# The first two feed-forward tiles as seven block products of an x that is scaled after the products

### What does this kernel compute?

```python
def rmsnorm(x, g):
    xf = x.astype(F32)
    y = xf * lax.rsqrt(jnp.mean(xf * xf, axis=-1, keepdims=True) + EPS)
    return (y * g.astype(F32)).astype(x.dtype)

def swiglu(h, w_gate, w_up, w_down):
    return (jax.nn.silu(h @ w_gate) * (h @ w_up)) @ w_down

# in hybrid_layer: D_MODEL = 1024, D_FF = 2816, 1032 tokens on each core
    x = x + 0.5 * swiglu(rmsnorm(x, g_ffn1), w1_gate, w1_up, w1_down)
    ...
```

### What was edited?

Tiles 0 and 1 are computed by the seven block products too. `Bt` now holds x times its gain alone, so that the operands of the block products do not depend on the norm; per chunk, VectorE forms the operand sums as x lands. The norm factors are computed with tokens on partitions: 128-token columns of the squares are the weights of small fp32 matmuls against one column of ones (`token_sums`), ScalarE and VectorE turn three columns into factors, and a matmul against the identity spreads them over all partitions (`spread_factors`). The factors are multiplied onto gate and up in every one of the 22 tiles, with eight more VectorE operations of 258 columns per tile (two each on gate 0, silu 0, up 1 and gate 1). The fp32 pairs, their 2 MB of separately loaded weights and the special place of the first down stage go away; the first down stage now lies in tile 2, as in the later stages. GpSimd no longer forms the third sum. The order in which x and the weights are loaded changes.

```diff
-BLOCKS = [("down", 0, b) for b in range(4)] + [("up", f, p) for f in (2, 3) for p in range(7)]
-for it_ in range(1, FFN_ITERS - 1):
+TOKENS_AT = (0, P, CW - P)
+
+
+BLOCKS = [("up", f_, p) for f_ in range(2) for p in range(7)]
+for it_ in range(FFN_ITERS - 1):
...
+            for i in range(4):
+                sp_.dma_start(x[:, 0, 2 * i:2 * i + 2], xT[0, :, 2 * i:2 * i + 2]).then_inc(x_first[i], 16)
+            for c in range(1, NC):
+                for i in range(2):
+                    ks = slice(KT // 2 * i, KT // 2 * (i + 1))
+                    sp_.dma_start(x[:, c, ks], xT[c, :, ks]).then_inc(x_in[c][i], 16)
+                if c == 1:
+                    sp_.dma_start(raw[:, 0, 0:BLK], ffn1[0, :, 0:BLK]).then_inc(first_in, 16)
+                    sp_.dma_start(raw[:, 0, BLK:TILE16], ffn1[0, :, BLK:TILE16]).then_inc(raw_in[0], 16)
+            up_slab(1)
...
+            def token_sums(c):
+
+                if c > 0:
+                    pe.wait_ge(std_ready, c)
+                pe.wait_ge(*((halves_squared, 2) if c == 0 else (halves_added, 2 * c)))
+                slices = KT // 2 if c == 0 else KT // 4
+                for j, o in enumerate(TOKENS_AT):
                     for i in range(2):
-                        mm = pe.matmul(out, ones, sq8[:, m, i], start=(i == 0), stop=(i == 1))
-                else:
-                    pe.wait_ge(sq_added, 7 * (m - 2))
-                    mm = pe.matmul(out, ones, ssum[:, m % 2], start=True, stop=True)
+                        for k in range(slices):
+                            mm = pe.matmul(ps[:, 7, j:j + 1], sq4[:, (2 * c + i) % 3, k, o:o + P], ones[:, 0:1],
+                                           start=(i == k == 0), stop=(i == 1 and k == slices - 1))
                 mm.then_inc(sum_full, 1)
+
+            def spread_factors(c):
+
+                pe.wait_ge(rstd_ready, c + 1)
+                if c > 0:
+                    pe.wait_ge(factors_out, c)
+                for j, o in enumerate(TOKENS_AT):
+                    mm = pe.matmul(ps[:, 6, o:o + P], token_rstd[:, c, j:j + 1].to_broadcast([P, P]), ident, start=True, stop=True)
+                mm.then_inc(factors_full, 1)
...
-            def pair(q, sum_of=None, sum_at=3):
-
-                j, c = pair_of(q)
-                if q >= 3:
-                    pe.wait_ge(pair_free, q - 2)
-                for k in range(KT):
-                    if j == 0:
-                        pe.wait_ge(xg_ready, 8 * c + k + 1)
-                    if q < 2 and k % 2 == 0:
-                        pe.wait_ge(first_in[4 * q + k // 2], 16)
-                    if k == sum_at and sum_of is not None:
-                        norm_sum(sum_of)
-                    for half, full in ((0, gate_full), (1, up_full)):
-                        o = half * KT * P + k * P
-                        mm = pe.matmul(bank(gate_bank(q) + half, CW), w_first[j][:, o:o + P], xg[:, c, k, :], start=(k == 0), stop=(k == KT - 1))
-                        if k == KT - 1:
-                            mm.then_inc(full, 1)
...
-                    if f == 2:
-                        pe.wait_ge(*((t3_ready, h + 1) if p == P7 else (t_ready, T_READY[p, h])))
-                        if p == P1:
-                            pe.wait_ge(pair_free, 5)
-                        elif p == P5:
-                            pe.wait_ge(acc_free, 21 + h)
-                        elif p == P2:
-                            pe.wait_ge(pair_free, 6)
+                    if f == 0:
+                        pe.wait_ge(*((late_ready, LATE[p, h]) if (p, h) in LATE else (first_ready, 5 + h) if p == P1 else (total_ready, 2 * NC - (p == P5))))
...
+            token_sums(0)
+            pe.wait_ge(xg_ready, 2 * KT)
             for _ in range(WARM):
                 pe.matmul(bank(6, 2 * P), ones, con[:, 0:2 * P], start=True, stop=True)
-
-            pair(0)
-            pair(1, 0)
-            pair(2, 1)
-            pair(3, 2)
-            pair(4)
-            pair(5)
-            down(0, 0, 24)
-            for f in (2, 3):
-                for p in range(7):
-                    product(f, p)
-            for it in range(1, LAST_IT):
+            product(0, P1)
+            spread_factors(0)
+            token_sums(1)
+            product(0, P5)
+            product(0, P6)
+            spread_factors(1)
+            token_sums(2)
+            product(0, P2)
+            spread_factors(2)
+            for p in (P7, P3, P4):
+                product(0, p)
+            for p in range(7):
+                product(1, p)
+            for it in range(LAST_IT):
...
+                j = 2 * m + i
+                if j >= 3:
+                    act.wait_ge(sum_full, (j - 1) // 2)
+                act.activation(sq4[:, j % 3], x[:, m, ks], ACT.Square).then_inc(halves_squared, 1)
+
+            def token_root(c):
+
+                act.wait_ge(sum_full, c + 1)
+                act.activation(token_rstd[:, c], ps[:, 7, 0:3], ACT.Sqrt, bias=eps, scale=1.0 / D).then_inc(std_ready, 1)
+
+            def factors_in(c):
+
+                act.wait_ge(factors_full, c + 1)
+                for h in range(2):
+                    ins = act.activation(factors[h][:, :, cols_of(c)], ps[:, 6, 2 * QW * h:2 * QW * (h + 1)].rearrange("p (i t) -> p i t", i=2),
+                                         ACT.Copy)
+                ins.then_inc(factors_out, 1)
+
+            def scaled(m, k0=0, k1=KT):
+
+                for k in range(k0, k1):
+                    act.wait_ge(x_first[k // 2] if m == 0 else x_in[m][k // 4], 16)
+                    act.activation(Bt[:, k // 4, :, k % 4, cols_of(m)], x[:, m, k, :].rearrange("p (i t) -> p i t", i=QUARTERS), ACT.Copy,
+                                   scale=con[:, C_G + k:C_G + k + 1]).then_inc(xg_ready, 1)
...
+            def first_high(c):
+
+                act.wait_ge(xg_ready, 8 * c + 4)
+                for h in range(2):
+                    act.activation(t_at(P1, h)[0][:, :, cols_of(c)], Bt[:, 0, 2 * h, :, cols_of(c)], ACT.Copy).then_inc(first_split, 1)
+
+            def total_high(p, c):
+
+                i = {P5: 0, P6: 2}[p]
+                act.wait_ge(t_summed, SUMMED[p, c])
+                act.activation(t_pairs[:, i:i + 2, 0, :, cols_of(c)], t_total(p, c), ACT.Copy).then_inc(total_split, 1)
...
+            scaled(0, 0, 4)
+            first_high(0)
+            scaled(0, 4, 8)
+            total_high(P5, 0)
             squares_of_half(0, 0)
+            total_high(P6, 0)
             squares_of_half(0, 1)
-            scaled(1)
+            scaled(1, 0, 4)
+            first_high(1)
+            scaled(1, 4, 8)
             squares_of_half(1, 0)
+            total_high(P5, 1)
+            block_high(0)
+            scaled(2, 0, 4)
+            first_high(2)
+            total_high(P6, 1)
+            scaled(2, 4, 8)
+            token_root(0)
+            total_high(P5, 2)
             squares_of_half(1, 1)
-            root(0)
-            pair(0)
-            scaled(2)
+            total_high(P6, 2)
+            block_high(1)
+            t_high(P2, 0)
+            t_high(P2, 1)
             squares_of_half(2, 0)
+            factors_in(0)
+            after_product(0, P1)
+            block_high(2)
+            token_root(1)
             squares_of_half(2, 1)
-            pair(1)
-            root(1)
-            for n in range(RING_SLOTS):
-                block_high(n)
-            pair(2)
-            root(2)
-            pair(3)
-            t_high(P1, 0)
-            t_high(P1, 1)
-            pair(4)
-            t_high(P5, 0)
-            t_high(P5, 1)
-            pair(5)
-            for p in (P7, P6, P2):
-                t_high(p, 0)
-                t_high(p, 1)
+            block_high(3)
+            factors_in(1)
+            t_high(P7, 0)
+            t_high(P7, 1)
+            token_root(2)
+            block_high(4)
+            t_high(P3, 0)
+            t_high(P3, 1)
+            factors_in(2)
+            t_high(P4, 0)
+            t_high(P4, 1)
...
+                dve.wait_ge(halves_squared, 2 * m + i + 1)
+                n = KT // 4
+                part = sq4[:, (2 * m + i) % 3]
+                tt(part[:, 0:n], part[:, 0:n], part[:, n:2 * n], ALU.add).then_inc(halves_added, 1)
...
+            def token_invert(c):
+
+                dve.wait_ge(std_ready, c + 1)
+                dve.reciprocal(token_rstd[:, c], token_rstd[:, c]).then_inc(rstd_ready, 1)
+
+            def total(p, c):
+
+                if p == P5:
+                    dve.wait_ge(xg_ready, 8 * c + 4)
+                    tt(t_total(P5, c), quadrant(0, 1, c), quadrant(0, 0, c), ALU.subtract).then_inc(t_summed, 1)
+                elif p == P6:
+                    dve.wait_ge(xg_ready, 8 * c + 8)
+                    dve.wait_ge(t_summed, SUMMED[P5, c])
+                    tt(t_total(P6, c), quadrant(1, 1, c), t_total(P5, c), ALU.subtract).then_inc(t_summed, 1)
                 else:
```

(183 more changed lines are left out.)

178 lines of the change are left out of this document (62 added, 116 removed).

### What does the profiler show before the change?

One profiled execution on the slowest core, in us unless ns is written; L12 is line 12 of the kernel. 1 busy time (PEld: TensorE's weight loads), 2 busy tenths in 40 slices (PEclk: granted clock), 3 DMA queues, 4 the chain that ended last, 5 costly groups with the idle time before them and its releaser, 6 DMA issues.

```text
span 1187.4 us, 20990 instructions; the slowest of 8 cores (1181.4 to 1187.4 us)
## 1 busy us (share of the span) xinstructions
PE 1158.9 (98%) x8657; PEld 1109.6 (93%) x8657; DVE 530.4 (45%) x1091; ACT 352.1 (30%) x745; POOL 431.0 (36%) x323
## 2 busy tenths in 40 slices
PE   8799899999999999999999999999999999999997
PEld 5469899999999999999999999999988998799997
DVE  0679544444545444544444447930654222532211
ACT  4543323232232314131313236414123421320011
POOL 0236746455554545454546458621131000000000
PEclk9899999999999999999999999999999999999999
DMA  9010111101120110101212112222026883278864
GB/s 263 27 36 1 71 37 54 55 37 71 36 72 36 63 45 37 72 36 36 72 36 72 37 57 88 76 67 72 1 72 202 269 273 111 102 265 284 285 237 170
DMA packets 22109, 116.81 MB, mean 98 GB/s; under 512 B 2648, under 2 KB 7128, under 8 KB 9216
## 3 DMA queue, kind: packets, MB, share of 16 engines
q1 hardware_dynamic: 22016, 115.49, 29.2%
HBM read 112.03 MB, written 1.73 MB: 96 GB/s over the span
## 4 chain that ended last, share of the span: by engine, by line
PE 86%; DVE 6%; ACT 3%; DMA 3%; SPq 1%; issue 1%; DVEq 0%; ACTq 0%
PE ps L887 20%; PE ps L889 19%; PE ps L888 19%; PE ps L1122 16%; PE ps L1056 2%; PE ps L1058 2%; PE ps L1057 2%; DMA x<-xT 1%; DVE t_lo L1812 1%; DMA raw<-mixw 1%; PE ps L1161 1%; DVE Bt L1806 1%; DMA own_w<-ownw 1%; DVE rstd L1775 1%; ACT xg L1457 1%
## 5 line engine op out<-in xcount | busy, mean ns | idle before, releaser
L887 PE MATMUL ps<-t_hi,r_hi 128*128 128x258 f32 x1120 | 317.3, 283 | 3.0 <-DVE aS L1900 3.0
L888 PE MATMUL ps<-t_lo,r_hi 128*128 128x258 f32 x1120 | 316.8, 283 | 0.0
L889 PE MATMUL ps<-t_hi,r_lo 128*128 128x258 f32 x1120 | 316.5, 283 | 0.0
L825 POOL TENSOR_TENSOR r_lo<-raw,r_hi 128x512 fp32r<-128x512 f32 x124 | 164.2, 1325 | 234.3 <-ACT r_hi L1495 234.3
L887 PEld LDWEIGHTS ps<-t_hi,r_hi 128*128 128x128 f32 x1120 | 212.6, 190 | 3.2 <-issue 3.2
L888 PEld LDWEIGHTS ps<-t_lo,r_hi 128*128 128x128 f32 x1120 | 212.6, 190 | 0.0
L889 PEld LDWEIGHTS ps<-t_hi,r_lo 128*128 128x128 f32 x1120 | 212.2, 189 | 0.0
L1883 DVE SCALAR_TENSOR_TENSOR x<-ps,x 128x344 f32<-128x344 f32 x264 | 134.7, 515 | 138.3 <-PE ps L889 138.3
L887 PE MATMUL ps<-act_hi,r_hi 128*128 128x344 f32 x528 | 170.5, 323 | 4.4 <-DVE x L1883 4.1
L889 PE MATMUL ps<-act_hi,r_lo 128*128 128x344 f32 x528 | 170.2, 322 | 0.0
L888 PE MATMUL ps<-act_lo,r_hi 128*128 128x344 f32 x528 | 169.1, 320 | 0.0
(11 more groups left out here) (318 smaller groups left out, 1790.4 us busy)
## 6 DMA issues: line engine op xcount, KB each, us to landing
own_w<-ownw SPq DMA_DIRECT2D x55, 1024.0 KB, 6.2
raw<-ffn SPq DMA_DIRECT2D x31, 1024.0 KB, 5.8
raw<-mixw SPq DMA_DIRECT2D x9, 1024.0 KB, 6.3
x<-xT SPq DMA_DIRECT2D x2, 1376.0 KB, 14.7
w_first<-ffn SPq DMA_DIRECT2D x8, 256.0 KB, 9.3
x<-xT SPq DMA_DIRECT2D x4, 344.0 KB, 8.3
kc<-kc_in SPq DMA_DIRECT2D x1, 1152.0 KB, 13.3
vc<-vc_in SPq DMA_DIRECT2D x1, 1152.0 KB, 17.9
```

Source lines behind the costliest of these rows:

```text
L825: pool.tensor_tensor(flat_block(r_lo, n), source_of(n), flat_block(r_hi, n).bitcast(F32), ALU.subtract).then_inc(blk_ready, 1)
L887: pe.matmul(out, w_hi, x_hi, start=start, stop=False)
L888: pe.matmul(out, w_hi, x_lo, start=False, stop=False)
L889: return pe.matmul(out, w_lo, x_hi, start=False, stop=stop)
```

### What were the times without the change?

| | before |
|---|---|
| time, median of 3 runs | 1191.76 us (1191.16 to 1194.73) |
| profiled execution, its own time | 1189.22 us |
| its span on the slowest core | 1187.4 us (cores 1181.4 to 1187.4) |
| granted TensorE clock, mean of the span | 0.992 |
| TensorE busy | 1158.9 us, 98% of the span |
| VectorE busy | 530.4 us, 45% |
| ScalarE busy | 352.1 us, 30% |
| GpSimd busy | 431.0 us, 36% |
| 1120 block product passes of one kind (`t_hi` by `r_hi`) | 317.3 us busy, overlapping the other two kinds |
| 704 fp32 passes of 136 columns (`h` by `own_w`) | 81.9 us busy |

### What was expected?

The start was taken to decide: tile 4 at 146 us instead of 153.3 gains 7 us, less 1 for VectorE's tail and 2 to 3 for low clock, leaving about 4: 1188.0 us, range 1181.5 to 1195.5.

### What happened to the run time?

Run time went up by 0.91%.

The changed kernel's median is 1206.74 us of five executions (1192.20, 1205.83, 1206.74, 1206.75 and 1208.49), against 1191.76 us before: a ratio of 1.0091 with a 95% interval of 1.0058 to 1.0124. Executions far above the rest, up to 1329.73 us for the kernel before, are left out of the ratio.

What follows compares the result with a forecast made beforehand.

Steps and rivals of the forecast that it cites:

- The failed step: the clock: At the start, TensorE at the low clock between its waits was to take 2 to 3 us off the gain.
- The tail of VectorE: Ahead of the last down stage, eight more 258-wide VectorE operations of 0.43 us per tile were to cost 1 us.
- a gain of 7 us: At the start, tile 4 was to begin at 146 us instead of 153.3 us.
- ScalarE's queue: In tile 0, ScalarE's scalings, squares, splits and other work, with waits to 54 us, put the tile's end at about 63 us.
- the first block product: In tile 0, it needs all of x scaled and split by ScalarE, and was put at about 28 us.
- The fear that sums at 6 us apiece would lead to 1196 us: Token sums between products cost 6 us, not 2.8, and tile 0 ends past 72 us; no chance of its own given.

Runs made afterwards that it cites:

- filled start: Changed kernel with 20 throw-away TensorE products before chunk 0's sums and 12 after, in place of 7 after: 1207.55, 1233.98, 1234.08 and 1235.09 us.

### Why was the prediction wrong?

The change was forecast to gain 4 us (1188.0, with 1181.5 to 1195.5 as the range), and it lost 15 (1206.74).

**The main cause: the same stretch of low clock costs 15 us in the new start and 4 in the old.** With either start two to eight cores can fall to a granted clock of 0.81 for about 160 us; in five of nine traced executions of these kernels and their variants some did so before 50 us. With the old start it is there nearly always: in a second trace of the kernel before, at 1194.55 us, on six cores, and, by the mean clocks, in all of 24 more timed executions of 1191.5 to 1195.2 us. There it begins at 12 to 16 us and ends at 172 to 177, while TensorE runs the fp32 pairs and often waits for ScalarE and VectorE. The slower passes fill the waits: from 16.5 to 200 us TensorE waits 3.5 us on average on the six cores with the stretch, and 14.1 on the two without. Those six reach tile 3's P6 only 1.1 us later than the two, and tile 4's at 187.0 us instead of 182.7.

With the new start it begins at 34 to 44 us and lasts to 195. There are no waits for it to fill: in a trace of the changed kernel at 1207.42 us, TensorE waits 4.9 us in the same window on the four cores with the stretch and 4.7 on the four without. Of the 15 us, 10.5 have been lost by tile 3's P6, and at tile 4's it is 197.2 us instead of 182.1. So the stretch takes about 15 us of TensorE's time in both starts (in the old one 4.3 us later and 10.6 us less waiting), and the old one hides most of it behind its waits. As the metric is the slowest core, one pair of cores is enough. The four slower executions of the changed kernel were not traced, but two or four cores of each have mean clocks of 0.968 to 0.973, as such cores have in the traces. With the new start alone and no scaling, executions took 1186 to 1188 us or 1198 to 1202, and its traced one of the upper group had cores at 1194.0 to 1199.8 us with the stretch and at 1181.5 and 1186.8 without. The difference of the two prices, 10.8 us, and the 3.4 us by which undisturbed cores grew (below) make 14.2 of the 15.0 us by which the medians differ.

**The failed step: the clock.** The forecast took 2 to 3 us off its gain for TensorE at the low clock between its waits, which is the price of short dips, and nothing for a low clock across dense work. On the cores that fell, that cost 15 us instead, 11 more than in the old start. That a clock of 0.81 can last for so long could not be read from the profiled execution of before, which has none; but its time was 1189.2 us, and the three timed ones took 1191.2 to 1194.7, which was passed over.

**The tail of VectorE was named and mis-sized.** Eight more operations per tile on VectorE were priced at 1 us, as a longer wait of TensorE ahead of the last down stage. The wait is 1.9 to 2.6 us instead of 0.2, and on three of eight cores a dip of some 4 us at half clock follows; spans of undisturbed cores grew by 3.4 us on average (1184.0 to 1187.4). The scaling alone, put into the kernel before, costs about the same: with the start stretch in both, its cores average 1192.4 us and those of the kernel before 1188.5. With the scaling left out of the changed kernel, three undisturbed executions in another round averaged 1181.5 to 1182.8 us over their cores, about 5 us less. With six throw-away products in that idle the dip went away and undisturbed cores averaged 2 us less.

**A stretch can also come behind this wait.** In traces of kernels that have this gap ahead of their last down stage, 12 of the 28 cores that had no stretch in the start fell to 0.81 at 726 to 736 us. Without the gap it was none of 18, and none of the 26 cores that had had the start stretch. A core with only this stretch took 1200 to 1210 us too: in the trace at 1207.42 us the slowest core, at 1205.6, was such a one, and the slowest with the start stretch had 1204.5. Which of the two the four slower executions of the changed kernel had is not known. The counts are weak: cores fall in groups, and eight of the 12 are from the one execution of 1233.98 us with a filled start. And two untraced executions of the kernel before, which has no gap, speak against a rule: at 1216.93 and 1220.32 us, with two and six cores at clocks of 0.947 to 0.949 and spans of 1215 to 1219 us, and the others at 0.971 to 0.973 and 1186 to 1192. That would fit a second stretch on cores that had one already.

**The start in undisturbed cores: a gain of 7 us was forecast and none came.** Tile 4's start was put at 146 us, 7 before that of the old kernel; it is at 152.7 (182.7 less the 30.0 us to the end of P6's first half). The forecast let ScalarE's queue set the end of tile 0, at 63 us, so that more work on TensorE under it would cost nothing. On core 6 tile 0 ends at 68.8. TensorE's own records of this core show where the first microseconds went (start, us, operation):

```profile
16.22 10.37 PE L908 MATMUL ps<-con,sq 128*128 128x1 f32 x48 [16.22 <-ACT sq L1447]
26.45 4.73 PE L1282 MATMUL ps<-con 128*128 128x256 f32 x12
```

The sums of chunk 0 were not priced at all: 48 passes of one column at 0.216 us. The warm-up products stand behind them, and the first block product starts at 31.3 us, though its operands were there at 28.7; 28 was forecast. The record has the clock at 1.00 all this time, but the work went at little more than half pace: later sums take 0.11 to 0.13 us a pass, and the warm-up products take 0.34 us a pass here (14 passes in 4.8 us) and 0.20 us where the same products fill the idle at 720 us. Then the sums between the products:

```profile
46.45 0.83 PE L918 MATMUL ps<-con,ex 128*128 128x128 f32 x6
47.11 2.74 PE L908 MATMUL ps<-con,sq 128*128 128x1 f32 x24
```

At 2.7 to 3.2 us each they were priced rightly (2.8). But the clock falls to 0.5 with the first of them, from about 37 to 44 us, so that P5 and a part of P6 run at half speed, and GpSimd's weight blocks (2.4 us), VectorE's queue ahead of P4 (2.2) and of tile 1's P1 (1.9 us) add waits. With 40 of the 48 passes of these sums cut, tile 4 comes 4.3 us earlier, nearly all of the 4.6 to 5.2 us that 40 passes take. So they are not hidden behind ScalarE, and they are the larger part of the missing 7 us; how the rest divides among the sums of chunk 0, the dip and the waits was not tested. With the scaling left out, tile 4's P6 came at 180.9 and 181.6 us on the two undisturbed cores, so the scaling may hide 1 us or so of a gain there; that is within the spread of the cores. The fear that sums at 6 us apiece would lead to 1196 us named the place, not the size nor the way: they took 2.7 to 3.2 us, and the loss came through the clock.

### What carries over to other kernels?

Replacing work that leaves TensorE waiting by denser work is worth less than its passes say: the waits were where a slower clock went unseen. On eight cores, take the clock and span of every core from several executions before a forecast, and ask for each stretch what it would cost at 0.81. A gap of 2 us on TensorE just before a dense stage is worth closing, by moving the work that is waited for or, failing that, with throw-away products: here the gap brought its own length, on some cores a dip of about 4 us, and on some it was followed by about 160 us at 0.81.

### What did the runs show of the hardware, and what stays open?

- A third level of TensorE's clock, 0.81 on average in every window outside the dips to 0.5, lasting 150 to 164 us, on neighbouring pairs of cores: from 12 to 16 us in the old start, from 34 to 44 in the new, from 726 to 736 and in one execution from about 1060 us. With the dip to 0.5 counted in that comes first on most cores in the new start, it is 157 to 164 us everywhere. In it, accumulations of six 344-column passes are 1.06 us apart instead of 0.95: 11 to 12% longer, not the 23% of the clock.
- At 726 to 736 us the stretch began 5 to 13 us behind the gap on TensorE, on five of the 12 cores with a dip to 0.5 between, on seven without. The two cores of a pair fell within 0.3 us of each other, though their gaps ended up to 3.5 us apart. So neither the dip nor the core's own place in the work sets the moment alone. In the new start, too, two cores went to 0.81 at 34 to 35 us without a dip to 0.5. In the old start it begins at 12 to 16 us, behind the warm-up products, in the first fp32 pair.
- Passes of one column keep TensorE busy by the record and still let the clock fall: the dip at 37 us on core 6 begins within a run of 24 of them (35.0 to 38.1 us) without any idle. With most of them cut, the first dip comes at 46 us or later.
- Not settled: what decides when and which pair falls, whether the gap ahead of the last down stage brings the late stretch, and whether the sums between the products cause the start stretch. Without most of them it was absent in one trace of eight cores; with the filled start, sums in place, it was absent too.
